# Fused channel stage, plain-sum merges, x scaled a step ahead and loads spread, in a two-sub-layer encoder kernel

## The chip, the cores and the metric

The kernel runs on 8 cores of one Trainium2 chip. Every core runs the same program on its own share of the rows; there is no exchange between cores. The time is the device time of the slowest core in microseconds (us). The time before is the median of three runs, 923.11 us (917.86, 923.11, 923.37).

## The reference

One encoder layer is run for one prompt of 2048 rows and for 8 running streams of 16 new rows each with a cache of 1024 rows, D = 1024, float32. Conditioning vectors give six modulation rows (shift, scale, gate; twice):

```python
sh1, sc1, g1, sh2, sc2, g2 = split(silu(c) @ w_mod + b_mod, 6)
proj = (rms_norm(x) * (1 + sc1) + sh1) @ w_in      # pool 256 | q 768 | k 768 | v 768 | forget 12
mix = concat([pool_mixer(u), attention(rms(q), rms(k), v, cumulated log forget)])
x = x + g1 * (mix @ w_out)
h2 = rms_norm(x) * (1 + sc2) + sh2
x = x + g2 * (square(relu(h2 @ w_up)) @ w_down)    # w_up 1024 x 4096, w_down 4096 x 1024
```

The attention has 12 heads of 64, is causal, and adds to each score the sum of the log forget gates between key and query. Outputs are x, the normed keys, the values, the log gates and the pool's last rows.

## The kernel before, in words

**Share of a core.** A core owns two of the sixteen 128-row tiles of the prompt, and one stream: 272 rows (ROWS). Activations of the channel stage lie turned, features on partitions, rows along the free axis. It computes keys and values of all sixteen tiles itself.

**Exactness.** TensorE multiplies in fp32r. Every factor x is split into hi (ScalarE copies x to fp32r) and lo (VectorE takes x − hi), and each product is three matmuls: hi·hi, hi·lo, lo·hi. So each weight tile passes load (SP's DMA queue), hi (ScalarE), lo (VectorE), and TensorE waits for lo.

**Stage `mixing`.** An opening makes modulation, queries and forget sums. Then a loop of 58 steps (i, each engine runs through the same steps by its own program) goes over NT = 51 key/value tiles, in blocks of four tiles, twelve blocks. A step projects one tile (L1800), evicts it with the norm (VectorE L1687), squares the keys (ScalarE L1563), norms them (roots on ScalarE, `ah`, `rh`, L1712 on VectorE), splits them (`t_ksplit`, ScalarE L1580 and VectorE L1714), turns them on TensorE (L1858) and copies them to `kT` (ScalarE L1557, two steps after the tile). From the end of a block on, four attention units of that block run one a step: scores (L1817, L1820), probabilities (VectorE L1728, ScalarE L1597), turning (L1832), values (L1847), and the sum into `O` (L1748). The next unit's queries and bias rows are loaded from ScalarE's DMA queue (L1532, L1535).

The tables EARLY, LATE and MODS say at which step each weight or x piece is split. In steps 0 to 3, 12 to 15, 24 to 27 and 36 to 39 two x pieces come in, and POOL multiplies each by 1 + scale (`scale`, L1438) before ScalarE and VectorE split it (L1522, L1627). POOL also copies the own keys out (`keep_own`) and the stream's keys (`keep_extra`), with DMAs of its own. In steps 32 to 46 "trips" run the stream's attention (kinds in TRIPS); their keys, forget rows and cache values are loaded in `stream_loads` by ScalarE's queue: in the trip "now" three pairs of values (L1089, L1090) and six rows (L1083), twelve DMAs in one go.

In steps 49, 53 and 57 (UNIT_AT_END) the parts of a head group are merged: weights from the maxima and sums (L1635 to L1652), then in two halves products and sums of the parts (`merge_half`, L1662 to L1672). The second half of merges 0 and 1 runs one step later. The merged heads are turned (`turn_mixed`, L1246) and split, and eight slices of the output projection follow (`project_out`, L1273).

**End of the stage.** For each of eight slices d VectorE adds residual and gate to give x2T (L136, L137), ScalarE squares it (L1312), VectorE sums the squares one by one (L1330), POOL makes h = x2T·(1 + scale) (L1342). The two first pieces of w_up are loaded when the first mixed rows are ready, and piece 0 is split by ScalarE and POOL (L1337). Then all semaphores are cleared and all engines meet at a barrier.

**Stage `channel_mixing`.** TensorE sums the squares over partitions with a matrix of ones (L2044); ScalarE takes the root (L1961), VectorE the reciprocal (L1997); VectorE and POOL multiply h by it (L2006, L1955), ScalarE adds the shift and makes h_hi (L1965), VectorE h_lo (L2003). The up loop goes over 32 column tiles f of 128, 24 matmuls 128x272 each (L2055); two tiles share one piece of w_up of 1 MB (L1971 hi, L2014 lo). ScalarE takes the relu from PSUM (L1983), VectorE squares (L2024), ScalarE and VectorE split the square (L1987, L2028). In ScalarE's order the next piece's split follows the relu of the odd tile. The down loop is 32 pieces of 24 matmuls (L2068).

## Time and profile before

| | us |
|---|---|
| median of three runs | 923.11 |
| the profiled execution | 919.85 |
| its span, core 6, the slowest | 918.1 |
| spans of cores 0 to 7 | 898.0, 910.8, 913.5, 901.2, 899.2, 910.9, 918.1, 898.4 |
| mean granted TensorE clock of the cores | 0.92 to 0.94 |
| busy on core 6: TensorE, VectorE, ScalarE, POOL | 795.4, 540.2, 411.3, 86.2 |

The rows come from core 6 unless a row's view says another. Times are from the start of the span. A row of the timeline gives start, duration, engine, line, operation with out<-in, shape and count, and in brackets how long the engine had been idle before it and what it waited for. PE is TensorE, DVE VectorE, ACT ScalarE; ACTq is ScalarE's queue issuing a DMA.

### The profile page before, as it was taken

The numbers are of one execution on the slowest core, as the hardware profiler recorded it, in microseconds if no ns is written. First come the engines' busy times: TensorE is split into PE (matmuls) and PEld (weight loads), VectorE is DVE, ScalarE is ACT, GpSimd is POOL, SyncE is SP. The second block draws the span as 40 slices with busy tenths as digits, with TensorE's granted clock in tenths as the row PEclk, the third lists the DMA queues.
The fourth block names the chain that finished last, engine by engine and source line by source line (L and its number), as shares of the span: only waits on it lengthen the run. The fifth ranks groups of instructions, "written<-read, shape, count | busy, mean of one in ns | idle before, by whom it ended". The sixth has DMA issues, their size and how long they took to land. (4 is left out here: it accounts for less than half of the span.)

```text
span 918.1 us, 15406 instructions; the slowest of 8 cores (898.0 to 918.1 us)
## 1 busy us (share of the span) xinstructions
PE 795.4 (87%) x5705; PEld 669.0 (73%) x5705; DVE 540.2 (59%) x1292; ACT 411.3 (45%) x914; POOL 86.2 (9%) x120
## 2 busy tenths in 40 slices
PE   2579666899997999899969999996587799999998
PEld 0357554568676877677747787885587799999998
DVE  0421458727567765666636765678784766664443
ACT  1332533515445654454525554663522555543331
POOL 0200122203150001100002000000005100000000
PEclk9989877879997999999989999999569799999999
DMA  8864823454343455676978857675810355545553
GB/s 251 262 215 170 221 79 128 114 148 133 95 120 92 132 160 162 169 199 175 233 185 203 237 140 232 170 210 131 247 49 1 106 174 180 197 141 174 176 177 104
DMA packets 69967, 149.02 MB, mean 162 GB/s; under 512 B 9878, under 2 KB 23879, under 8 KB 67717
## 3 DMA queue, kind: packets, MB, share of 16 engines
q1 hardware_dynamic: 48693, 116.09, 41.3%
q10 hardware_dynamic: 19792, 29.80, 13.9%
q0 software_dynamic: 1408, 2.15, 0.7%
q8 instruction: 46, 0.75, 0.3%
q14 instruction: 28, 0.23, 0.1%
HBM read 137.00 MB, written 11.00 MB: 161 GB/s over the span
## 5 line engine op out<-in xcount | busy, mean ns | idle before, releaser
L1800 PE MATMUL bank<-t_w_hi,t_x_hi 128*128 128x512 f32 x384 | 163.3, 425 | 0.0
L1800 PE MATMUL bank<-t_w_lo,t_x_hi 128*128 128x512 f32 x384 | 153.3, 399 | 0.0
L1800 PE MATMUL bank<-t_w_hi,t_x_lo 128*128 128x512 f32 x384 | 153.3, 399 | 0.0
L1800 PEld LDWEIGHTS bank<-t_w_hi,t_x_hi 128*128 128x128 f32 x384 | 74.6, 194 | 25.5 <-issue 7.1
L1800 PEld LDWEIGHTS bank<-t_w_hi,t_x_lo 128*128 128x128 f32 x384 | 74.1, 193 | 17.2
L1800 PEld LDWEIGHTS bank<-t_w_lo,t_x_hi 128*128 128x128 f32 x384 | 74.4, 194 | 13.4 <-issue 0.5
L1623 DVE TENSOR_TENSOR t_w_lo<-t_raw,t_w_hi 128x512 fp32r<-128x512 f32 x72 | 48.8, 693 | 48.9 <-ACT t_w_hi L1504 48.8
L2068 PE MATMUL c_ps_d<-c_a_lo,c_dn_hi 128*128 128x272 f32 x256 | 74.3, 290 | 0.0
L2068 PE MATMUL c_ps_d<-c_a_hi,c_dn_lo 128*128 128x272 f32 x256 | 73.8, 288 | 0.0
L2068 PE MATMUL c_ps_d<-c_a_hi,c_dn_hi 128*128 128x272 f32 x256 | 73.7, 288 | 0.0
L2018 DVE TENSOR_TENSOR c_dn_lo<-c_dn_raw,c_dn_hi 128x1024 fp32r<-128x1024 f32 x32 | 39.2, 1225 | 43.7 <-ACT c_dn_hi L1977 43.7
L1597 ACT ACTIVATE t_probs<-t_probs,least 128x128 f32<-128x128 f32 (+2 forms) x84 | 46.1, 551 | 34.3 <-DVE least L1728 32.8
L1580 ACT ACTIVATE t_ksplit<-t_kvn 128x256 fp32r<-128x256 f32 x48 | 20.0, 417 | 92.2 <-DVE t_kvn L1712 92.2
L1847 PE MATMUL bank<-t_v,t_pT 128*128 128x128 f32 x408 | 59.9, 295 | 0.9 <-DVE O L1748 0.9
L1977 ACT ACTIVATE c_dn_hi<-c_dn_raw 128x1024 fp32r<-128x1024 f32 x32 | 33.9, 1059 | 55.8 <-PE c_ps_d L2068 55.8
L1858 PE MATMUL bank<-ident_r,t_ksplit 128*128 128x128 f32 x192 | 23.8, 249 | 38.2 <-DVE t_ksplit L1714 38.2
L1858 PEld LDWEIGHTS bank<-ident_r,t_ksplit 128*128 128x128 f32 x192 | 21.4, 144 | 48.3 <-DVE t_ksplit L1714 44.0
L1847 PEld LDWEIGHTS bank<-t_v,t_pT 128*128 128x128 f32 x408 | 54.6, 208 | 1.1 <-DVE t_pT L1733 1.0
L1557 ACT ACTIVATE t_kT<-bank 128x512 fp32r<-128x512 f32 x48 | 28.5, 594 | 55.6 <-PE bank L1858 30.5
L1438 POOL TENSOR_TENSOR t_raw<-t_raw,modT 128x512 f32<-128x512 f32 x32 | 33.8, 1074 | 181.7 <-DMA t_raw<-in_xt 181.6
L1687 DVE SCALAR_TENSOR_TENSOR t_kvn<-bank,rstd,t_bias 128x512 f32<-128x512 f32 x48 | 35.8, 746 | 23.2 <-PE bank L1800 19.0
L2068 PEld LDWEIGHTS c_ps_d<-c_a_hi,c_dn_hi 128*128 128x128 f32 x256 | 48.3, 189 | 0.0
(359 smaller groups left out, 1890.6 us busy)
## 6 DMA issues: line engine op xcount, KB each, us to landing
t_raw<-in_w_kv SPq DMA_DIRECT2D x72, 256.0 KB, 4.2
t_raw<-in_w_mod SPq DMA_DIRECT2D x64, 256.0 KB, 4.9
up_raw<-in_w_up SPq DMA_DIRECT2D x16, 1024.0 KB, 5.3
c_dn_raw<-in_w_down SPq DMA_DIRECT2D x32, 512.0 KB, 4.3
t_brow<-brow ACTq DMA_DIRECT2D x46, 256.0 KB, 6.1
q_raw<-in_w_mod SPq DMA_DIRECT2D x16, 512.0 KB, 10.8
t_raw<-in_xt SPq DMA_DIRECT2D x32, 256.0 KB, 4.9
q_raw<-in_xt SPq DMA_DIRECT2D x14, 512.0 KB, 10.6
```

The source lines that it names most:

```text
L1438: pool.tensor_tensor(x, x, wide[:, 4 * item[2]:4 * item[2] + 4, :], ALU.mult).then_inc(S["scaled"], 1)
L1557: act.activation(kT[b % 2][:, :, s * P:(s + 1) * P], ps_kt, ACT.Copy).then_inc(S["kT_ready"], 1)
L1580: act.activation(ksplit[:, :, 0, :], by_head(kvn[n % 2][:, 0:GW]), ACT.Copy).then_inc(S["k_hi_ready"], 1)
L1597: act.activation(p, p, ACT.Exp, scale=-1.0, bias=least[:, piece, HG * g + h:HG * g + h + 1], accum_out=total[:, piece, HG * g + h:HG * g + ...
L1623: dve.tensor_tensor(w_at(w_lo, item), raw_of(item)[:], w_at(w_hi, item).bitcast(F32), ALU.subtract).then_inc(S["split_ready"], 1)
L1687: dve.scalar_tensor_tensor(kvn[n % 2][:], ps_kv[(i - 1) % 2][:], keep.rstd[:, 4 * q + s:4 * q + s + 1], bias[:, g, :], ALU.mult, ALU.add). ...
L1800: last = pe.matmul(ps_kv[i % 2][0:m, :], a, c[:, at, :], start=(k == 0 and j == 0), stop=(k == KT - 1 and j == 2))
L1847: last = pe.matmul(ps_o[:, n * P:(n + 1) * P], pT[u % 2][:, part, cols], v[(HG * b + s) % V_RING][:, h, :], start=(s == first and part == ...
L1858: last = pe.transpose(ps_kt[:, h, :], ksplit[:, h].rearrange("p a d -> p (a d)"), keep.ident_r[:])
L1977: act.activation(dn_hi[s % DB][:], dn_raw[s % DB][:], ACT.Copy).then_inc(S["dn_hi_ready"], 1)
L2018: dve.tensor_tensor(dn_lo[s % DB][:], dn_raw[s % DB][:], dn_hi[s % DB][:].bitcast(F32), ALU.subtract).then_inc(S["dn_ready"], 1)
L2068: last = pe.matmul(ps_d[d % 3][:, 0:ROWS], w[s % DB][:, i, :], x[:, f, :], start=(f == 0 and j == 0), stop=(f == FT - 1 and j == 2))
```

## The change

- **x:** POOL scales the x pieces of step i+1 in step i, ahead of keep_own and keep_extra; those of step 0 before the loop.
- **Loads:** the trips' loads are dealt out over more trips; values of half 0 at "new" 0, "new" 1 and "early" 0, of half 1 at "values" 0, "turned" 0 and "early" 1; the second half's rows three at "now" and three at "first".
- **Merges:** the parts shared by two tiles are weighted for each into a tile of its own (`shared`), so that all later instructions are plain sums; the second half of merge 0 runs at step NT+1 = 52 instead of 50, and its turning and split two steps later. The wait for `biased` moves from step NT+4 to NT+2.
- **Last keys:** at step NT the copy of the last keys' turned tile stands ahead of the splits of that step.
- **Channel stage fused into the same block:** no clearing, no barrier. h is split without norm or shift; two more columns hold the shift; VectorE multiplies the product by rms from PSUM, copies the two shift sums, and ScalarE takes the relu in two parts with those as bias. The split of the next w_up piece stands ahead of the relu. The squares are summed in a tree. up_raw waits for all scores. Both first pieces are split by ScalarE and VectorE.

```diff
+MERGE_END = [NT + 1, UNIT_AT_END[1] + 1, UNIT_AT_END[2]]
+VALUES_AT_0 = [("new", 0), ("new", 1), ("early", 0)]
+VALUES_AT_1 = [("values", 0), ("turned", 0), ("early", 1)]
...
             if kind == "now":
-                act.wait_ge(E["tripped"], 1)
                 act.wait_ge(x_out, 48 * len(X_ITEMS))
-                load_values(act, 0)
-                load_rows(act, 1)
-            if kind == "first":
-                act.wait_ge(E["tripped"], TRIP_NO[kind, g] + 1)
-                load_keys(act, g, 1)
...
+                load_rows(act, 1, range(3))
+            if (kind, g) == ("first", 0):
+                load_keys(act, 0, 1)
+                load_rows(act, 1, range(3, 6))
...
+            for n, pairs_at in enumerate((VALUES_AT_0, VALUES_AT_1)):
+                if (kind, g) in pairs_at:
+                    load_values(act, n, pairs_at.index((kind, g)))
...
+            scale(EARLY[0])
             for i in range(STEPS):
...
-                scale(EARLY[i])
+                if i + 1 < STEPS:
+                    scale(EARLY[i + 1])
...
+                if i == NT:
+                    keep_keys(key_tile(NT - 1))
                 split(LATE[i])
...
+                dve.tensor_tensor(shared[:].rearrange("p n (h d) -> p n h d", d=HD), piece(4, 3), wide(share[:, 0, 4:7, heads], 3), ALU.mult)
                 dve.tensor_tensor(piece(0, 1), piece(0, 1), wide(share[:, 0, 0:1, heads], 1), ALU.mult).then_inc(S["newton"], 1)
-                for k in range(3):
-                    dve.wait_ge(S["newton"], n + 1 + k)
-                    for a in range(2):
-                        done = dve.scalar_tensor_tensor(O[:, a, cols], O[:, 4 + k, cols], picks[:, a, k:k + 1], O[:, a, cols], ALU.mult, ALU.add)
...
+                dve.tensor_tensor(piece(1, 6), piece(1, 6), wide(share[:, 1, 1:7, heads], 6), ALU.mult).then_inc(S["newton"], 1)
+                dve.tensor_tensor(part(0, 1), part(0, 1), shared[:, 0:1, :], ALU.add)
...
+        def load_up(sp, s):
+            if s < 2:
+                sp.wait_ge(E["m_ready"], 2)
+                sp.wait_ge(S["scored"], UNITS)
...
+                for c, cols in conditions:
+                    scale = keep.part(4, c)[:, d:d + 1].broadcast_to([P, cols.stop - cols.start])
+                    pool.tensor_tensor(h[:, d, cols], x2T[:, d, cols], scale, ALU.mult)
+                pool.tensor_copy(h[:, d, ROWS:HC], keep.modT[:, 3 * KT + d, :]).then_inc(E["h_ready"], 1)
...
+            for f in range(FT):
+                if f % UP_G == UP_G - 1 and f // UP_G + 2 < UPS:
+                    up_high(act, f // UP_G + 2)
+                act.wait_ge(E["ps_out"], 2 * f + 2)
+                for cond, cols in conditions:
+                    last = act.activation(r[:, f % 2, cols], r[:, f % 2, cols], ACT.Relu, bias=shifted[:, f % 2, cond:cond + 1])
...
+                act.activation(a_hi[:, f, :], act_sq[:, f % 2, :], ACT.Copy).then_inc(E["m_hi_ready"], 1)
...
+                dve.tensor_copy(shifted[:, f % 2, :], ps_u[f % 3][:, ROWS:HC]).then_inc(E["ps_out"], 1)
+                dve.tensor_tensor(r[:, f % 2, :], ps_u[f % 3][:, 0:ROWS], rms[:], ALU.mult).then_inc(E["ps_out"], 1)
+                if f:
+                    a_low(f - 1)
+                if f % UP_G == UP_G - 1 and f // UP_G + 2 < UPS:
+                    up_low(dve, f // UP_G + 2)
...
+                dve.tensor_tensor(act_sq[:, f % 2, :], r[:, f % 2, :], r[:, f % 2, :], ALU.mult).then_inc(E["relu_squared"], 1)
...
+                        last = pe.matmul(ps_u[f % 3][:, 0:HC], w[s % 2][:, k, i * P:(i + 1) * P], x[:, k, :],
+                                         start=(k == 0 and j == 0), stop=(k == KT - 1 and j == 2))
...
+                if f == 0:
...
+                    pe.matmul(ps_n[:, 0:ROWS], ones[:], sum2[:], start=True, stop=True).then_inc(E["rms_chain"], 1)
```

## Rows read from the trace of the kernel before

**Rows 1.** The head of the profile page.
```profile
span 918.1 us, 15406 instructions; the slowest of 8 cores (898.0 to 918.1 us)
```

**Rows 2.** The chain of waits: start us, us, what, from the stage border.
```profile
718.78 99.03 PE c_ps_u L2055 x765
```

**Rows 3.** TensorE's waits: total us, times, longest us.
```profile
PE bank L1858 <- DVE t_ksplit L1714: 38.2, 12, 8.2
...
PE bank L1817 <- DMA t_qT<-qd: 6.7, 1, 6.7
PE c_ps_n L2044 <- DVE c_ones L1995: 5.9, 1, 5.9
PE c_ps_u L2055 <- DVE c_h_lo L2003: 5.4, 1, 5.4
```

**Rows 4.** Windows: PE, PEld, DVE, ACT, POOL busy (count), granted clock, DMA, GB/s.
```profile
276.00:288.00 12.00, 6.99 (x28) 5.76 (x29) 9.89 (x27) 6.15 (x18) 1.10 (x2) 0.57 0.47 109
```

**Rows 5.** Timeline, all engines, 266 to 284 us.
```profile
273.07 4.04 POOL L1438 TENSOR_TENSOR t_raw<-t_raw,modT 128x512 f32<-128x512 f32 x4
...
274.82 2.84 DVE L1627 TENSOR_TENSOR t_x_lo<-t_raw,t_x_hi 128x512 fp32r<-128x512 f32 x1 [4.20 <-ACT t_x_hi L1522]
...
278.11 0.68 DVE L1627 TENSOR_TENSOR t_x_lo<-t_raw,t_x_hi 128x512 fp32r<-128x512 f32 x1
...
281.01 0.75 PE L1858 MATMUL bank<-ident_r,t_ksplit 128*128 128x128 f32 x4 [7.44 <-DVE t_ksplit L1714]
```

**Rows 6.** VectorE's timeline, 128 to 170 us.
```profile
134.80 2.85 DVE L1627 TENSOR_TENSOR t_x_lo<-t_raw,t_x_hi 128x512 fp32r<-128x512 f32 x1 [2.60 <-ACT t_x_hi L1522]
```

**Rows 7.** Timelines of ScalarE and TensorE, 428 to 482 us.
```profile
436.35 0.60 ACT L1557 ACTIVATE t_kT<-bank 128x512 fp32r<-128x512 f32 x1 [4.87 <-issue]
...
474.22 0.60 ACT L1557 ACTIVATE t_kT<-bank 128x512 fp32r<-128x512 f32 x1 [12.99 <-issue]
...
478.72 0.75 PE L1858 MATMUL bank<-ident_r,t_ksplit 128*128 128x128 f32 x4 [8.05 <-DVE t_ksplit L1714]
```

**Rows 8.** The source view of line 1089, the value loads.
```profile
DMA to landing us min/median/max: 7.0/8.7/9.7
```

**Rows 9.** Timelines of ScalarE and TensorE, 628 to 660 us.
```profile
637.22 0.42 ACT L1563 ACTIVATE t_ksq<-t_kvn 128x256 f32<-128x256 f32 x1 [4.08 <-DVE t_kvn L1687]
...
646.35 0.60 ACT L1557 ACTIVATE t_kT<-bank 128x512 fp32r<-128x512 f32 x1
...
647.05 0.44 PE L1817 MATMUL bank<-t_kT,t_qT 128*128 128x128 f32 x1 [4.09 <-issue]
```

**Rows 10.** TensorE's timeline on core 4, 630 to 670 us.
```profile
652.87 0.48 PE L1817 MATMUL bank<-t_kT,t_qT 128*128 128x128 f32 x1 [10.98 <-DMA t_qT<-qd]
```

**Rows 11.** Timelines of POOL and ScalarE, 696 to 726 us.
```profile
700.62 7.45 POOL L1342 TENSOR_TENSOR h<-x2T,modT 128x256 f32<-128x256 f32 x16 [1.69 <-DVE x2T L137]
...
724.03 0.40 ACT L1983 ACTIVATE c_r<-c_ps_u 128x272 f32<-128x272 f32 x1 [0.37 <-PE c_ps_u L2055]
```

**Rows 12.** Groups by line, VectorE, 697 to 712 us: busy us, mean ns.
```profile
L1330 DVE TENSOR_TENSOR sum<-sum,sq 128x272 f32<-128x272 f32 x6 | 2.9, 486 | 0.0
```

**Rows 13.** Timelines of ScalarE and VectorE, 758 to 772 us.
```profile
757.61 1.91 ACT L1971 ACTIVATE c_up_hi<-up_raw 128x2048 fp32r<-128x2048 f32 x1
...
759.55 2.29 DVE L2014 TENSOR_TENSOR c_up_lo<-up_raw,c_up_hi 128x2048 fp32r<-128x2048 f32 x1 [1.36 <-ACT c_up_hi L1971]
...
761.76 0.44 DVE L2028 TENSOR_TENSOR c_a_lo<-c_a,c_a_hi 128x272 fp32r<-128x272 f32 x1
762.12 0.43 DVE L2024 TENSOR_TENSOR c_a<-c_r 128x272 f32<-128x272 f32 x1
...
763.67 1.91 ACT L1971 ACTIVATE up_hi<-up_raw 128x2048 fp32r<-128x2048 f32 x1
```

**Rows 14.** Groups by line and shape, 720 to 815 us: busy us, mean ns.
```profile
L1965 ACT ACTIVATE c_h_hi<-h,modT 128x256 fp32r<-128x256 f32 x3 | 1.5, 498 | 0.1
...
L1965 ACT ACTIVATE c_h_hi<-h,modT 128x16 fp32r<-128x16 f32 x3 | 0.9, 292 | 0.0
```

More of the change, by code:

```diff
@@ new lines, in up_high, with up_low @@
+        def up_high(act, s):
+            act.wait_ge(up_in[s % 2], 16 * (s // 2 + 1))
+            if s >= 2:
+                act.wait_ge(E["projected"], UP_FROM + UP_G * (s - 1))
+            act.activation(up_hi[s % 2][:], up_raw[s % 2][:], ACT.Copy).then_inc(S["hi_ready"], 1)
+        def up_low(dve, s):
+            dve.wait_ge(S["hi_ready"], up_split(s))
+            dve.tensor_tensor(up_lo[s % 2][:], up_raw[s % 2][:], up_hi[s % 2][:].bitcast(F32), ALU.subtract).then_inc(S["split_ready"], 1)
@@ L1335, in end_pool @@
-        def end_pool(pool):
-            pool.wait_ge(E["up_hi_ready"], 1)
-            pool.tensor_tensor(up_lo0[:], up_raw[0][:], up_hi0[:].bitcast(F32), ALU.subtract).then_inc(E["up_ready"], 1)
-            for d in range(KT):
-                pool.wait_ge(E["x2_ready"], d + 1)
-                for c, cols in ((0, slice(0, OWN)), (1, slice(OWN, ROWS))):
-                    scale = keep.part(4, c)[:, d:d + 1].broadcast_to([P, cols.stop - cols.start])
-                    pool.tensor_tensor(h2[:, d, cols], x2T[:, d, cols], scale, ALU.mult)
@@ L1423, in _ @@
                     load_first_units(UNIT_AT[i + 2])
-            load_up(sp)
+            for s in range(2):
+                load_up(sp, s)
             end_loads(sp)
-            sp.wait_ge(Q["stored"], STORED)
+            channel_sp(sp)
         @block.gpsimd
@@ L2074, in build @@
+            channel_pe(pe)
 def build(nc, t):
```

428 lines of the change are left out of this document (200 added, 228 removed).

## The prediction, made before the changed kernel ran

> **What bounds the kernel now.** I read the span first [rows 1]: 918.1 us on the slowest core, 20 us above the fastest, so the slowest core's own stalls count. The profiled execution took 919.85 us, 1.75 us around the span; it lies 3.3 us under the median of the runs shown, 923.11. The chain of waits [rows 2] says that from 718.78 us on there is nothing but matmuls: c_ps_u for 99.03 us, then c_ps_d. The chain goes no further back than the stage border, so the waits of TensorE come next [rows 3]. The largest line is the turning of keys, L1858, which waits for VectorE's t_ksplit 12 times, 38.2 us in all, 8.2 at the longest; the scores L1817 wait 6.7 us for queries, and the stage border costs 5.9 and 5.4 us. The windows [rows 4] show that a stall also costs clock: 276 to 288 us has a granted clock of 0.57, so some ten of the twelve us ran at the 1.2 GHz level, right behind a stall of TensorE; the same stands behind two more of the stalls below, whose rows are not repeated. Last I read the timelines around each stall, to see which instruction was late first [rows 5 to 11], and the up loop's own beat [rows 13].
>
> **x scaled a step ahead.** At 273.07 us POOL scales two x pieces back to back, 4.04 us, having first served keep_extra [rows 5]. ScalarE's x_hi and VectorE's x_lo wait for it, 4.20 us of the latter; and x_lo takes 2.84 us while POOL runs, where the second piece, after POOL has ended, takes 0.68 at 278.11. All of it lies ahead of t_ksplit, and TensorE sits idle 7.44 us until 281.01. With the first scale a step earlier the wait of 4.20 goes; the lengthening goes only if the second scale no longer meets x_lo, since its landing, not POOL, may set it. Gain: 4 us if only the wait goes, 7.4 plus 2 of the five us that ten us of half clock cost if everything goes (part of them TensorE would have waited anyway); I take 7. The same happens at 134.80 us, where x_lo takes 2.85 us [rows 6] and TensorE's longest wait of 8.2 us follows, but there VectorE is busy with the forget chain too: 1 to 6 us, I take 4. In the other steps POOL waits for x to land, and an earlier place gives nothing. What is queued behind the moved scale on POOL is keep_own, keep_extra and their DMAs; they feed output and the samples' rows, steps ahead of their use: 0. **Sum 11 (5 to 15).**
>
> **Loads spread.** In the step "now" ScalarE issues 12 DMAs with nothing between, and stands 12.99 us until its next ACTIVATE, t_kT at 474.22; t_ksplit is late by that, and TensorE waits 8.05 us [rows 7]. Afterwards no step issues more than four at a time. That this is absorbed is seen at 436.35: the ten DMAs of another step cost ScalarE 4.87 us [rows 7], and no wait of TensorE of even one us follows. So 8.05 goes, and about 3 us for the half-clock stretch behind it, which is like that of [rows 4]: 6 to 13, I take 11. Each DMA costs its issue wherever it stands, so ScalarE's total stays. The new wait: the last pair of the second half's values is issued two steps ahead of its use instead of four, and a value load takes 7.0 to 9.7 us to land [rows 8]; TensorE may wait between 0 and that spread, 2.7. I take 0.5, as only the slowest would be late. **Sum 10.5 (4 to 13).**
>
> **Merges, last keys, first weights of the up projection.** The second half of merge 0 leaves the step in which the last key tile is evicted for a step two later; its turning moves likewise. It is plain sums now: the six scalar_tensor_tensor and two adds of each half become six adds, one of them three tiles wide, and one product doubles in width. While the old half ran, ScalarE waited 4.08 us for the eviction behind it [rows 9]; by its widths the new one takes about as long, 3 to 4 us, and counts as unchanged. The copy of the last keys goes ahead of four weight splits and the rows behind them: it started at 646.35, and TensorE's score waited 4.09 us for it until 647.05 [rows 9]. So the score of the last block comes 4 us earlier by the copy and up to 4 by the merge. But VectorE then has the merge to do in these same steps, in which its evictions and probabilities follow each other closely; the projection out starts earlier by less than the sum. Third, the two 1 MB loads up_raw now wait for all scores. On core 4 they went out ahead of a unit's queries, and TensorE waited 10.98 us [rows 10]; on core 6 they went out later, and its wait of 6.72 us for queries [rows 3] was the merge. They still have the projection out to land in: 0. **Sum 5 (2 to 8) on the slowest core.**
>
> **Fused channel stage.** Barrier and clearing go; h is now x2·(1+scale) without the norm, the norm is multiplied into the product behind TensorE, and the shift rides as two more columns (274 for 272: 0.7 us over the loop at most). Call T0 POOL's start on the first projected slice, 700.62. Before, the first tile of up was read at 724.03 = T0+23.4 [rows 11], the second a beat of 3.03 later. Now POOL makes h: its 16 instructions of two a slice took 7.45 us [rows 11], 0.93 a slice, and a third, a copy of two columns, is added, between nothing and the 0.39 of a narrow one; I take 1.15 a slice, so h is whole at T0+9.2. Behind it ScalarE's copy, VectorE's h_lo, each about 0.44, and three matmuls: first tile T0+11, second, with the ones matmul between and some of it at half clock, about T0+18.4 (17 to 22), against 26.4. Gain 8 (4 to 9.5).
> The lower end is the two engines in each other's way. In the trace VectorE's x_lo took 2.84 us beside POOL [rows 5]; sum<-sum,sq beside the same POOL work as here took 0.49 [rows 12], little more than alone, and I lean to the latter as the same stretch. The Trainium skill, page "SBUF — State Buffer", section "Who interferes with whom", has it that a VectorE instruction with two SBUF inputs and a GpSimd instruction reading SBUF shut each other out for a whole instruction, which h_lo and the scale both are; by that a slice takes the two in turn, about 1.5 us, and the first tile comes near T0+13.8.
>
> **The up loop pays.** Before, a pair of tiles takes 6.06 us (up_hi at 757.61, the next at 763.67), and up_lo comes on time [rows 13]. Now the split of the next weights stands ahead in ScalarE's and VectorE's order, and both have more to do per tile. The ring for a pair: up_hi 1.91; up_lo 2.29; the square of the tile 0.44; the shift's copy and the next tile's product with rms, 0.1 and 0.44; its relu, now from SBUF in two parts with a bias (nearest [rows 14]: 0.50 and 0.29, overlapping to 0.7); its square 0.44; a_hi 0.44; then the next up_hi. The sum is 6.8; successive instructions of one engine overlap by 0.08 (up_lo from 759.55 for 2.29, the next at 761.76), so 6.6 [rows 13]. That is 0.55 over 6.06, for 14 pairs 7.7, less the slack of 1.9 us that a split has on its use (6.06 less 1.91 and 2.29): 5.8 us of new waiting, in TensorE's waits for up_lo at every second tile. If the handoffs overlap better than that: 0; at 0.4 more a pair: 11. With the columns 6.5. **Sum of the stage +1.5 (−7 to +9).** The down projection keeps its form: 0.
>
> **All together** 11 + 10.5 + 5 + 1.5 = 28 us off core 6, that is 892 of the profiled 919.85. The other cores have waits of the same kinds and start below it; where one of them gains less and ends last, I put down 1 us. Half of the 3.3 us to the median on top: **895 us**.
>
> **Rivals.**
> (a) *TensorE still sets the up loop.* For it: by the durations above VectorE is busy 5.1 us of a pair and ScalarE 4.2, so only the ring, not the load, holds them. Then 5.8 back: 889.
> (b) *Freed waits are taken up by the next.* t_ksplit was late 12 times; behind POOL's scale stands VectorE, busy in the same steps. If the second x piece still meets x_lo, the values are late, and VectorE sets the last steps so that the merge's move gives nothing, the gain is 4+1+8+0+1.5, about 14.5: 908. Against it: the largest two stalls each have one plain late instruction.
> (c) *The fused border is in its own way.* By VectorE and POOL in turns, as in x_lo's row, the first tile comes 3 us later, the norm with it: 898. The page named above is the rule for this.
> (d) *Slower: the ring of the up loop.* It is passed 14 times, and what a pair takes over 6.06 us is paid each time, less the 1.9 of slack once. Without any such waiting the time would be (a)'s 889; 8.6 us a pair gives the whole gain back (14 times 2.54, less 1.9, is 34), and at 9.4 the time is 889 + 45 = 934. For that each of the ring's seven handoffs must take 0.4 us more than I put down. For it: the copy, the product with rms and the relu from SBUF with a bias are shapes the loop of before doesn't have. Against it: a handoff there takes 0.03 us (757.61 plus 1.91 to 759.55).
> (e) *The change doesn't make the keys sooner*, as the evictions before set them: merge and copy give 0, 900.
>
> **Chances.** Forecast (889 to 901) 0.45, (a) 0.15, (b) 0.17, (c) 0.08, (d) 0.05, (e) 0.10. A measurement of this kernel tells about 1% from no change (9 us: below 914 or above 932). All of forecast, (a), (c) and (e), and most of (b), are faster; the rest of (b) and half of (d) are within 1%: faster 0.87, same 0.08, slower 0.05. The range runs from (a) with the terms' upper ends, 880, to (b) with its lower, 912.
>
> **What would show it.** Steps right: no TensorE wait of 7 us near 275 nor of 8 near 470, no 13 us hole in ScalarE, x_lo nowhere near 2.8; the last block's score 8 us earlier against its last key tile; nothing of 5 us between the projection out and c_ps_u; c_ps_u some 5 us longer, with waits of half a us for up_lo at every second tile. Wrong: t_ksplit waits of the same total at other places, or c_ps_u over 115 us.

## The result, and the profile after

The changed kernel took 910.88 us, the median of four runs (909.31 to 912.02); the kernel before, run beside it, took 920.50 (917.86 to 923.37). The ratio is 0.9894, 95% interval 0.985 to 0.9937. A second set of runs gave 0.9886 (0.9842 to 0.9931). So some 10 us came of the 28 predicted. In the table of the experiments, ratios compare undisturbed runs alone; where a median stands above what its ratio gives, disturbed runs are in it.

The profiled execution of after took 912.02 us. The head of its page:

```profile
span 910.2 us, 15443 instructions; the slowest of 8 cores (896.2 to 910.2 us)
```

Now core 2 ends last. Core 6, on which the prediction was worked out, fell from 918.1 us to 902.8, that is by 15.3; the mean of the eight cores from 906.2 to 901.7, and in the second profile of the same kernel to 897.5. What a part is worth must therefore be read over all cores, stage by stage. I took each core's timeline, marked the starts of the 48 evictions of key tiles on VectorE (numbered 0 to 47) and the first and last matmul of the projections out, up and down, and took the mean of the eight cores:

| stage, us | before | after | after, second profile |
|---|---|---|---|
| start to eviction 0 | 139.2 | 136.2 | 135.7 |
| evictions 0 to 3 | 36.9 | 35.6 | 35.6 |
| 3 to 4 | 22.3 | 26.5 | 26.1 |
| 4 to 12 | 83.1 | 79.8 | 80.0 |
| 12 to 30 | 170.5 | 171.9 | 171.7 |
| 30 to 31 | 18.5 | 9.5 | 9.5 |
| 31 to 32 | 7.7 | 12.9 | 11.9 |
| 32 to 45 | 122.2 | 124.2 | 122.2 |
| 45 to 47 | 24.3 | 19.5 | 19.5 |
| 47 to projection out | 42.5 | 42.4 | 42.2 |
| projection out | 25.8 | 26.2 | 26.1 |
| its end to end of up | 112.6 | 112.7 | 112.7 |
| down, and the rest | 100.6 | 104.3 | 104.3 |

A difference of two us in 12 to 30 or 32 to 45 is scatter: the two profiles of the change differ by 2.0 in 32 to 45, and versions below with the same code in 12 to 30 take 169.7 to 172.5 us there. The other rows repeat within 1.0 us, and each gain has its loss beside it: 0 to 12 against the step 3 to 4, step 30 against step 31, and the stage border against the down projection.

TensorE's waits on core 6 of after (total us, times, longest us), beside [rows 3]:

```profile
PE bank L2035 <- DVE t_ksplit L1890: 17.6, 8, 5.5
PE bank L1269 <- DVE modT L122: 6.9, 1, 6.9
PE bank L1495 <- DVE h_lo L1427: 3.1, 4, 0.9
PE bank L105 <- DMA t_raw<-in_w_mod: 3.0, 2, 2.5
PE bank L1515 <- DVE c_dn_lo L1452: 2.4, 2, 1.3
PE bank L1495 <- DVE c_up_lo L1378: 1.1, 5, 0.2
PE bank L1495 <- DVE up_lo L1378: 0.9, 4, 0.2
```

The waits for t_ksplit fell by 20.6 us here, near the 23.7 of the three stalls that the prediction spoke of; the span of this core fell by 15.3 and the time of the kernel by some 10. So waits that go are not time that goes. The timelines show where it went. First the two places of x (start us, us, engine, line, what; in brackets the idle time before and who ended it):

```profile
149.09 0.75 PE L2035 MATMUL bank<-ident_r,t_ksplit 128*128 128x128 f32 x4 [5.48 <-DVE t_ksplit L1890]
...
264.10 2.47 DVE L1875 TENSOR_SCALAR vh<-ssh 128x4 f32<-128x4 f32 x1
264.48 2.05 POOL L1605 TENSOR_TENSOR t_raw<-t_raw,modT 128x512 f32<-128x512 f32 x2
...
269.39 0.75 PE L2035 MATMUL bank<-ident_r,t_ksplit 128*128 128x128 f32 x4 [4.42 <-DVE t_ksplit L1890]
```

At the place of [rows 5] x_lo no longer waits for POOL. But POOL now scales the x of the *next* step while VectorE works on the chain to this step's keys, and a tensor_scalar of four columns takes 2.47 us instead of 0.17. TensorE's wait goes from 7.44 to 4.42 only. At 149 us the wait goes from 8.2 to 5.48.

Now ScalarE and TensorE around the loads:

```profile
459.81 0.34 ACTq L1103 DMA_DIRECT2D s_keys<-in_ckT  x1
...
462.05 3.79 ACTq L1107 DMA_DIRECT2D s_logits<-nfs  x2
465.94 0.60 ACT L1713 ACTIVATE t_kT<-bank 128x512 fp32r<-128x512 f32 x1 [5.09 <-issue]
...
470.20 0.61 PE L105 MATMUL bank<-t_raw,cT 128*2 128x128 f32 x8 [2.51 <-DMA t_raw<-in_w_mod]
```

The hole of 12.99 us [rows 7] is gone. In its place the step "first", one later, issues the load of keys and three loads of rows, and has a hole of 5.09. TensorE's wait of 2.51 us there is not for ScalarE, though: it is for a piece of w_mod, and behind it TensorE runs at half clock (a granted clock of 0.50 from 470 to 475 us, the 1.2 GHz level). In the two profiles of the change the step 31 to 32 takes 8.8 to 9.8 us on the four cores where TensorE has no such wait of 0.8 us or more, and 10.2 to 16.0 on the other twelve; before it took 7.3 to 8.3. The end of the stream, and the merge's turning at its new place:

```profile
638.67 0.16 DVE L122 TENSOR_TENSOR modT<-bank,bmT 128x8 f32<-128x8 f32 x1
638.89 1.11 PE L1269 MATMUL bank<-ident,O 128*128 128x128 f32 x4 [6.93 <-DVE modT L122]
```

And the channel stage: the border, the beat of the up loop, and the start of down.

```profile
681.74 0.79 POOL L1367 TENSOR_TENSOR h<-x2T,modT 128x256 f32<-128x256 f32 x2
...
688.82 0.99 POOL L1367 TENSOR_TENSOR h<-x2T,modT 128x256 f32<-128x256 f32 x2 [0.41 <-DVE x2T L137]
688.90 0.83 DVE L1427 TENSOR_TENSOR h_lo<-h,h_hi 128x274 fp32r<-128x274 f32 x1 [0.17 <-ACT h_hi L1391]
...
694.61 0.43 PE L1495 MATMUL bank<-h_hi,up_lo 128*128 128x274 f32 x1
...
696.42 1.28 PE L1502 MATMUL bank<-sum,ones 128*128 128x272 f32 x2 [1.38 <-DVE sum L1439]
...
702.50 0.16 DVE L1459 COPY c_shifted<-bank 128x2 f32<-128x2 f32 x1 [0.40 <-PE bank L1495]
...
739.77 0.40 PE L1495 MATMUL bank<-h_hi,c_up_hi 128*128 128x274 f32 x1 [0.20 <-DVE c_up_lo L1378]
...
746.36 0.40 PE L1495 MATMUL bank<-h_hi,up_hi 128*128 128x274 f32 x1 [0.22 <-DVE up_lo L1378]
...
803.15 0.36 PE L1515 MATMUL bank<-c_a_hi,c_dn_hi 128*128 128x272 f32 x1 [1.30 <-DVE c_dn_lo L1452]
...
807.46 0.36 PE L1515 MATMUL bank<-c_a_hi,c_dn_hi 128*128 128x272 f32 x1 [1.05 <-DVE c_dn_lo L1452]
```

A slice of the border takes 1.53 us (687.29, then 688.82, of POOL's first instruction), with POOL's 0.99 and h_lo's 0.83 in turns. A pair of tiles of up takes 6.59 us (739.77 to 746.36), with a small wait at each pair; the ring is there, as predicted, though only from about the twelfth tile on: before it a pair takes 6.11 to 6.2. The down projection has two waits that the prediction does not have. Behind its last matmul POOL clears the semaphores, in after and in before:

```profile
L2100 POOLq EVENT_SEMAPHORE_RANGE_CLEAR  x1: 854/854/854, 901.6 to 901.6; - x1
```

```profile
L2093 POOLq EVENT_SEMAPHORE_RANGE_CLEAR  x2: 174/514/853, 709.5 to 917.6; - x2
```

The long clearing (0.85 us) that stood at the border before, at 709.5, now stands at the end, where 0.17 stood. So most of the 0.9 us that the end is longer is the clearing, moved and not gone.

### The profile page after: what moved, and what is told of

It reads as the page before. It is cut to its first block, busy times and chain, and to the rows that moved or that the text cites. A ratio compares the mean times of both kernels' runs of the same rounds, so it can differ in the third digit from the quotient of the medians.

```text
span 910.2 us, 15443 instructions; the slowest of 8 cores (896.2 to 910.2 us)
## 1 busy us (share of the span) xinstructions
PE 796.8 (88%) x5705; PEld 668.1 (73%) x5705; DVE 549.3 (60%) x1324; ACT 418.2 (46%) x938; POOL 82.4 (9%) x124
## 4 chain that ended last, share of the span: by engine, by line
PE 49%; DVE 20%; ACT 13%; issue 7%; DMA 7%; SPq 2%; ACTq 1%; POOL 1%; DVEq 0%; POOLq 0%
PE bank L1977 19%; PE bank L1515 10%; PE bank L944 3%; PE bank L2024 3%; DMA t_raw<-in_w_mod 2%; PE bank L1296 2%; ACT c_r L1407 2%; DMA q_raw<-in_w_mod 2%; DVE t_w_lo L1797 2%; DMA qd<-O 2%; DVE c_a L1468 2%; PE bank L105 2%; ACT up_hi L1374 1%; ACT c_up_hi L1374 1%; DVE t_x_lo L1801 1%
## 5 line engine op out<-in xcount | busy, mean ns | idle before, releaser
L1515 PE MATMUL bank<-c_a_hi,c_dn_hi 128*128 128x272 f32 x256 | 74.3, 290 | 2.4 <-DVE c_dn_lo L1452 2.4
L1515 PE MATMUL bank<-c_a_hi,c_dn_lo 128*128 128x272 f32 x256 | 74.1, 289 | 0.0
L1515 PE MATMUL bank<-c_a_lo,c_dn_hi 128*128 128x272 f32 x256 | 73.7, 288 | 0.0
L1605 POOL TENSOR_TENSOR t_raw<-t_raw,modT 128x512 f32<-128x512 f32 x32 | 36.6, 1166 | 173.0 <-DMA t_raw<-in_xt 173.0
L1515 PEld LDWEIGHTS bank<-c_a_hi,c_dn_hi 128*128 128x128 f32 x256 | 48.2, 188 | 2.7 <-issue 2.7
L1515 PEld LDWEIGHTS bank<-c_a_lo,c_dn_hi 128*128 128x128 f32 x256 | 48.3, 189 | 0.0
L1515 PEld LDWEIGHTS bank<-c_a_hi,c_dn_lo 128*128 128x128 f32 x256 | 48.2, 188 | 0.0
```

The costliest lines, as they stand in the source:

```text
L1515: last = pe.matmul(ps_d[d % 3][:, 0:ROWS], w[s % DB][:, i, :], x[:, f, :], start=(f == 0 and j == 0), stop=(f == FT - 1 and j == 2))
L1605: pool.tensor_tensor(x, x, wide[:, 4 * item[2]:4 * item[2] + 4, :], ALU.mult).then_inc(S["scaled"], 1)
```

## The experiments

Each is the changed kernel with one edit, or several joined. "Mean" is the mean span of the eight cores in its profile.

| kernel | median us (lowest to highest) | ratio to before (95%) | mean us |
|---|---|---|---|
| change, again (e5) | 907.08 (903.92 to 909.04) | 0.9886 (0.9842 to 0.9931) | 897.5 |
| e1 x in its own step | 909.64 (908.05 to 925.61) | 0.9926 (0.9894 to 0.9958) | 900.8 |
| e2 loads bunched | 909.93 (905.06 to 911.85) | 0.9937 (0.9911 to 0.9963) | 900.4 |
| e3 h without POOL | 902.89 (902.10 to 904.62) | 0.9875 (0.9852 to 0.9897) | 893.4 |
| e4 split in halves | 897.41 (895.56 to 899.05) | 0.9808 (0.9785 to 0.9831) | 888.9 |
| e6 merge back | 906.94 (905.29 to 910.96) | 0.9898 (0.9837 to 0.9959) | 897.9 |
| e7 matmuls ahead of keys | 911.99 (904.73 to 918.59) | 0.9871 (0.9817 to 0.9926) | 897.1 |
| e8 matmuls at the end | 909.32 (906.96 to 953.50) | 0.9886 (0.9831 to 0.9942) | 898.3 |
| e9 rows at once | 901.57 (899.97 to 905.98) | 0.981 (0.9736 to 0.9884) | 895.1 |
| e10 x behind the keys | 900.58 (895.39 to 959.97) | 0.9759 (0.9672 to 0.9845) | 886.9 |
| e11 = e3 + e4 | 897.47 (896.39 to 898.29) | 0.9753 (0.9674 to 0.9833) | 887.5 |
| e12 = e3 + e4 + e9 + e10 | 896.79 (882.69 to 909.65) | 0.9625 (0.9508 to 0.9742) | 875.5 |
| e13 matmuls in the waits | 906.40 (902.03 to 925.15) | 0.9881 (0.9835 to 0.9927) | 889.6 |
| e14 = e12 + e13 | 883.90 (881.35 to 896.87) | 0.9633 (0.9599 to 0.9666) | 873.1 |
| e15 = e12 again | 888.68 (882.19 to 936.04) | 0.9691 (0.9621 to 0.9761) | 877.8 |

### x a step ahead: undone, and behind the keys

```diff
-            scale(EARLY[0])
...
-                if i + 1 < STEPS:
-                    scale(EARLY[i + 1])
+                scale(EARLY[i])
```

> The changed kernel with x scaled in its own step again, nothing else undone. In the changed kernel the two t_ksplit waits at the first key tile and near 270 us are 5.5 and 4.4 us instead of 8.1 and 7.4, but the step between the fourth and fifth key tile takes 26.5 us instead of 21.5 on seven of eight cores, with 10 us of half clock in it. Theory 1 (the shorter waits are given back as half clock): undone, the waits are 8.1 and 7.4 again, that step is back at 21.5, and the time is that of the changed kernel within 2 us, ratio to before 0.988 to 0.992. Rival (x ahead is worth its 5.7 us of waits, and the long step has another cause, such as the run): the long step stays at 26.5 and the time is 5 to 6 us more, ratio 0.995 to 0.997.

Against the change's second profile: the opening 138.6 (135.7), evictions 0 to 3 37.1 (35.6), 3 to 4 22.6 (26.1), 4 to 12 83.0 (80.0); together 3.9 us longer (3.1 against the first profile). The mean span does not show it: 3.3 longer than in the second profile, 0.9 shorter than in the first. So by its stages scaling ahead gains 3 to 4 us, not 11: it wins 7.4 and gives 3.5 back in a single step. The opening's part is no accident of one profile: it takes 138.6 and 139.2 us in the two kernels that scale in the same step, and 135.0 to 137.3 in all the others.

```diff
+                n = key_tile(i - 1)
                 if i + 1 < STEPS:
+                    if n is not None and i > 6 and any(item[0] == "x" for item in EARLY[i + 1]):
+                        pool.wait_ge(S["k_lo_ready"], n + 1)
                     scale(EARLY[i + 1])
-                n = key_tile(i - 1)
```

> The changed kernel with POOL's scaling of the x pieces of blocks two to four held until VectorE has written t_ksplit of its step. In the changed kernel a scaling of 2.05 us lies beside the key chain near 264 us, where a tensor_scalar of 0.17 us takes 2.47, and TensorE waits 4.4 us. Theory 1 (POOL and VectorE shut each other out there): the wait falls to about 2 us, the eight steps from the fifth to the thirteenth key tile take 78 instead of 80 us, 2 us less in all. Rival (the scaled pieces are then late for the next step's split): the wait moves there, 0 to 2 us more.

Evictions 4 to 12 take 75.2 us for 80.0, and 12 to 24 take 108.8 for 112.3: 8.3 us in all, for the 2 expected. Core 6, around the second place:

```profile
263.68 0.17 DVE L1877 TENSOR_SCALAR vh<-ssh 128x4 f32<-128x4 f32 x1
...
266.67 0.53 PE L2037 MATMUL bank<-ident_r,t_ksplit 128*128 128x128 f32 x4 [0.85 <-DVE t_ksplit L1892]
266.70 2.04 POOL L1605 TENSOR_TENSOR t_raw<-t_raw,modT 128x512 f32<-128x512 f32 x2 [2.37 <-DVE t_ksplit L1892]
```

POOL's work starts when the keys are split; vh takes 0.17 us again and TensorE's wait is 0.85 instead of 4.42. So it was POOL's place in time beside VectorE that held the gain back. In steps 12 to 24 the earlier place gave nothing (112.3 us before and in the change), as predicted, but a place behind the keys gives 3.5. The Trainium skill, page "SBUF — State Buffer", section "Who interferes with whom", names tensor_scalar among the VectorE operations that can take the ports shared with GpSimd, and the trace agrees, 2.47 us against 0.17. It also says that whoever issues first holds them; by the recorded starts (264.10 before 264.48) that would be VectorE, and VectorE it was that took longer; so the recorded starts do not bear that out, and the trace shows no other sign of which went first.

### The clock in the first key tiles

Behind the wait at 149 us the step 3 to 4 takes 26 us on all cores, where before seven of eight took 21.4 to 22.8. The granted clock tells the two apart. In the change TensorE is at half clock twice on every core: some 10 to 20 us behind eviction 0, and again from 37 us behind it until 47 to 51, which is in step 3 to 4. Ahead of the second stretch stands a gap of 1.54 us, on core 6:

```profile
173.38 0.40 PE L1056 MATMUL bank<-q_band_a,O 128*64 128x128 f32 x2 [1.55 <-DVE O L888]
```

Before, the second stretch of seven cores began 23 to 27 us behind eviction 0 and was over by 34, within the first three tiles; these take 36.8 us on six of the seven and 37.9 on one. Only core 6 had the gap of 1.54 us and the stretch from 37 us on, and it alone took 27.2 us for the step; core 0 had a gap of 0.97 there and no such stretch. So the step's loss goes with where the stretch at half clock falls, and what stands right ahead of that is the gap, not the wait at 149 us, 24 us earlier. I put matmuls of 128x128 on no data of use ahead of the turning of keys, 60 in step 2, and 40 (e7) or 16 (e13) in a later one.

```diff
                 if key_tile(i - 1) is not None:
+                    if i in WARM_AT:
+                        pe.wait_ge(S["evicted"], i)
+                        for _ in range(WARM_AT[i]):
+                            pe.matmul(ps_kv[(i + 1) % 2][:, 0:P], keep.ident_r[:], keep.ident_r[:], start=True, stop=True)
                     turn_keys(key_tile(i - 1))
...
+WARM_AT = {2: 60, 4: 40}     (e7)
+WARM_AT = {2: 60, 3: 16}     (e13)
```

> The changed kernel with 60 extra matmuls of 128x128 on the identity before the turning of the first key tile and 40 two steps later, written to a bank that is begun anew afterwards; nothing of the computation changes. Theory 1 (what x ahead gains is lost to the 1.2 GHz level that follows the short stalls): the two half-clock stretches of 10 us near 148 and 176 us shrink or go, the step of 26.5 us falls to 21 to 22, and the time is 5 to 8 us less, ratio 0.982 to 0.986. Rival (VectorE's chain, not TensorE's clock, sets these steps): the clock rises and the steps stay, less than 1 us.

Inconclusive: step 3 to 4 stayed at 26.4. The forty stood where TensorE had nothing to wait for and took 4.5 us themselves, as much as the clock gave back.

> The changed kernel with extra matmuls of 128x128 on the identity only where TensorE waits: 60 before the turning of the first key tile, 16 before that of the second; nothing of the computation changes. From the first to the fifth key tile the changed kernel takes 61.7 us and the kernel before 59.2, with two stretches of 10 us at half clock. If the clock takes the gain: those stretches shrink, the 61.7 fall to 57 to 58, and the time is 4 us less. If VectorE's chain takes it: 61 to 62 whatever the clock, within 1 us.

Step 3 to 4 takes 22.2 us in the mean. On seven cores the four tiles take 57.0 to 58.1 us, and their one stretch at half clock lies 23 to 31 us behind eviction 0; on core 2, which had another from 37 us on, 61.2; means of the change 61.7 and 62.1, before 59.2. Windows of e13 at the same place of the program (columns as in [rows 4]; core 2 reaches it 8 us later), core 1 and then core 2:

```profile
155.00:167.00 12.00, 12.00 (x61) 8.61 (x59) 9.38 (x26) 5.90 (x15) 3.17 (x6) 0.78 0.49 133
167.00:179.00 12.00, 12.00 (x69) 7.62 (x68) 4.21 (x12) 4.02 (x12) 0.24 (x1) 1.00 0.40 116
```

```profile
163.00:175.00 12.00, 10.74 (x60) 7.79 (x59) 9.63 (x27) 5.54 (x14) 3.48 (x7) 0.89 0.48 129
175.00:187.00 12.00, 12.00 (x49) 7.55 (x49) 3.52 (x11) 3.67 (x11) 0.00 (x0) 0.57 0.43 116
```

In the second window both cores have TensorE busy all the time; one does it at 1.00 and one at 0.57. What differs is the window ahead: core 1 had no gap, core 2 lacked 1.26 us. So the extra 4 us of the step are clock. Of the time, e13's interval overlaps that of the change: as a whole run it settles nothing.

### The loads

```diff
             if kind == "now":
...
-                load_rows(act, 1, range(3))
-            if (kind, g) == ("first", 0):
-                load_keys(act, 0, 1)
-                load_rows(act, 1, range(3, 6))
+                for a in range(PAIRS):
+                    load_values(act, 0, a)
+                load_rows(act, 1, range(HS))
```

> The changed kernel with the trips' loads in their old bunches. Theory 1 (spreading takes 8.9 us out of one step and puts 6.4 into the next, where w_mod pieces land late beside the keys and rows and the clock halves): undone, the two steps take 18.4 and 7.7 us again instead of 9.5 and 14.1, and the time is 2 to 3 us above the changed kernel, ratio 0.992 to 0.994. Rival (the spreading was worth the whole stall of 8 us and the other losses lie elsewhere): 8 us more, ratio 0.997 to 1.0.

With the loads as before the change, 30 to 31 takes 17.9 us (9.5) and 31 to 32 takes 7.8 (11.9): spreading wins 8.4, and 4.1 to 5.0 come back a step later. The mean span is 2.9 us longer than in the second profile of the change, 1.3 shorter than in the first.

```diff
-                load_rows(act, 1, range(3))
+                load_rows(act, 1, range(HS))
             if (kind, g) == ("first", 0):
                 load_keys(act, 0, 1)
-                load_rows(act, 1, range(3, 6))
```

> The changed kernel with all six forget rows of the second half loaded at the trip 'now', so that the trip 'first' loads its keys alone. In the changed kernel the step after the keys and three rows takes 12 to 14 us, where it took 7.7 before the change, with ScalarE held 5 us by its DMAs and TensorE waiting for w_mod pieces. Theory 1 (ScalarE's queue in that one step makes it): the step falls to 8 to 9 us, the step before it stays near 9.5, and the time is 3 us less, ratio 0.985. Rival (the DMA engines are full there, over 0.9 busy in the windows, and the pieces come late whoever issues what): the step stays at 11 to 12 or its loss moves one step, less than 1 us.

30 to 31 takes 10.3 us and 31 to 32 takes 7.9. ScalarE on core 6:

```profile
452.44 3.70 ACTq L1106 DMA_DIRECT2D s_logits<-nfs  x6
456.24 0.60 ACT L1712 ACTIVATE t_kT<-bank 128x512 fp32r<-128x512 f32 x1 [3.98 <-issue]
...
462.37 0.34 ACTq L1102 DMA_DIRECT2D s_keys<-in_ckT  x1
```

Six loads of rows in the step "now" cost 3.70 us where two in the step "first", behind the load of keys, cost 3.79. What makes an issue dear stays open. That the load of keys stands ahead of it in the queue is not enough: before, six rows right behind such a load took 3.44 us, on core 6:

```profile
432.02 0.75 ACTq L1079 DMA_DIRECT2D s_keys<-in_ckT  x1
...
432.80 3.44 ACTq L1083 DMA_DIRECT2D s_logits<-nfs  x6
```

For TensorE another number counts. The two pieces of w_mod that go out just ahead of the keys, in the change and then in e9, on core 6:

```profile
DMA to landing us min/median/max: 6.0/8.3/10.7
```

```profile
DMA to landing us min/median/max: 4.0/4.1/4.3
```

TensorE's wait for them is gone in e9, on all eight cores none of 0.8 us is left, and the clock in the step stays at 1.00. So what came back in step 31 is in the main a late w_mod and the half clock behind it. The rival, that the pieces come late whoever issues what, falls, since the step is at 7.9; that the rows, sent out beside w_mod, hold it up in the DMA engines is not separated from ScalarE's queue by any run.

### The merge's place

```diff
-MERGE_END = [NT + 1, UNIT_AT_END[1] + 1, UNIT_AT_END[2]]
+MERGE_END = [UNIT_AT_END[0] + 1, UNIT_AT_END[1] + 1, UNIT_AT_END[2]]
```

Its turning and the wait for the biases move back with it; the plain sums and the early copy of the keys stay.

> The changed kernel with the second half of merge 0, its turning and the wait for the last modulation rows back in their old steps; the plain sums and the early copy of the last keys stay. Theory 1 (VectorE sets the last steps, so a merge costs its 3.3 us wherever it stands after step 48): the last two evictions come 3.5 us later (24 us for the last three tiles instead of 19.5) and the projection out follows 3 to 5 us sooner (38 to 39 us after the last eviction instead of 42), the wait of 5 to 7 us for the last modulation rows goes, and the time is within 2 us of the changed kernel. Rival (the move is worth the 4 us that the key tiles gain): 3 to 4 us more.

From eviction 45 to the projection out: 66.8 us before, 61.7 in the change, 23.0 + 39.7 = 62.7 here. Of the 5 us gained, 4 come without the move, by the early copy of the keys and the plain sums together, and 1 with it.

The new wait of 6.93 us at 638.89 stands behind work of VectorE that fills these steps anyway. To see whether TensorE or its clock matters there, 12 matmuls of 128x512 without use were added to each of the last steps:

```diff
+            def warm(n):
+                for _ in range(n):
+                    pe.matmul(bank[0][:, 0:W], keep.ident_r[:], kT[1][:, 0, 0:W], start=True, stop=True)
```

> The changed kernel with twelve extra matmuls of 128x512 in each of steps 52 to 57, in three groups of four, written to a bank that the projection out begins anew; nothing of the computation changes. In the changed kernel the clock stands at its lower level for 41 us around these steps. Theory 1 (VectorE sets these steps, so TensorE's clock matters only where the projection out begins): the projection out starts at most 2 us sooner and its first 5 us run at full clock, 2 to 4 us less in all. Rival (each score, turning and value product lies on the path at half clock): 6 to 10 us less. Second rival (the extra matmuls are in the way): 0 to 5 us more.

Windows of core 6, after and then e8:

```profile
640.00:660.00 20.00, 14.03 (x65) 13.15 (x64) 16.42 (x49) 7.58 (x21) 0.00 (x0) 0.50 0.50 180
```

```profile
640.00:660.00 20.00, 19.52 (x112) 16.82 (x111) 15.91 (x48) 7.46 (x22) 0.00 (x0) 0.93 0.44 161
```

The clock rises from 0.50 to 0.93, and VectorE's busy time stays at 16 of 20 us. The stage takes 3 us more, the projection out behind it 1.7 less: no gain, where 2 to 4 us were expected. VectorE sets these steps.

### The channel stage

First h without POOL: ScalarE scales and rounds in one instruction, VectorE takes the rest from x2 directly, and the shift's columns are copied once.

```diff
-                    pool.tensor_tensor(h[:, d, cols], x2T[:, d, cols], scale, ALU.mult)
-                pool.tensor_copy(h[:, d, ROWS:HC], keep.modT[:, 3 * KT + d, :]).then_inc(E["h_ready"], 1)
...
-                act.activation(h_hi[:, d, :], h[:, d, :], ACT.Copy).then_inc(E["m_hi_ready"], 1)
+                    last = act.activation(h_hi[:, d, cols], x2T[:, d, cols], ACT.Copy, scale=keep.part(4, c)[:, d:d + 1])
...
-                dve.tensor_tensor(h_lo[:, d, :], h[:, d, :], h_hi[:, d, :].bitcast(F32), ALU.subtract).then_inc(E["m_ready"], 1)
+                    last = dve.scalar_tensor_tensor(h_lo[:, d, cols], x2T[:, d, cols], keep.part(4, c)[:, d:d + 1], h_hi[:, d, cols].bitcast(F32),
+                                                    ALU.mult, ALU.subtract)
```

> The changed kernel with h_hi made by ScalarE straight from x2T with the scale as its factor, and h_lo by VectorE as x2T times scale less h_hi; POOL only makes the ones. In the changed kernel a slice of h takes 1.53 us, POOL's two scalings and VectorE's h_lo (0.83 instead of 0.45) in turns. Theory 1 (the turns of POOL and VectorE set the pace): a slice takes 1.1 us, the first up tile ends 3 to 4 us earlier after the projection out, and the time is 3 us less, ratio 0.985 to 0.987. Rival (ScalarE's square and two copies set the pace at 1.25, or the sum of squares and the reciprocal come last anyway): 0 to 2 us.

VectorE on core 6:

```profile
684.22 0.62 DVE L1427 SCALAR_TENSOR_TENSOR h_lo<-x2T,modT,h_hi 128x256 fp32r<-128x256 f32 x2
...
685.39 0.63 DVE L1427 SCALAR_TENSOR_TENSOR h_lo<-x2T,modT,h_hi 128x256 fp32r<-128x256 f32 x2
```

A slice takes 1.17 us (684.22 to 685.39) instead of 1.53, though VectorE has more to do in it; the stage falls from 112.7 to 110.2. The time does not settle it, as the interval overlaps that of the change.

Then the weights' split in halves, one half in every tile, instead of a whole split leading every second tile:

```diff
-            act.activation(up_hi[s % 2][:], up_raw[s % 2][:], ACT.Copy).then_inc(S["hi_ready"], 1)
+            act.activation(up_hi[s % 2][:, half_k(half), :], up_raw[s % 2][:, half_k(half), :], ACT.Copy).then_inc(S["hi_ready"], 1)
...
-                if f % UP_G == UP_G - 1 and f // UP_G + 2 < UPS:
-                    up_low(dve, f // UP_G + 2)
+                if f and (f - 1) // UP_G + 2 < UPS:
+                    up_low(dve, (f - 1) // UP_G + 2, (f - 1) % UP_G)
```

> The changed kernel with each piece of w_up split in two halves of four slices, one half per tile instead of one piece per two tiles. Theory 1 (the ring of split, square, product, relu sets the up loop: 6.57 us a pair, TensorE waits 0.5 at every second tile, and the first two w_down splits are late by 1.6 and 1.3): the ring of a tile is 2.95 us, under the 3.05 of TensorE, so a pair takes 6.1, the two waits of the down loop shrink, and the time is 6 to 8 us less, ratio 0.981 to 0.984. Rival (VectorE's load or the handoffs, not the order, set it): a pair stays at 6.4 to 6.6 and the time moves less than 2 us.

```profile
PE bank L1500 <- DVE h_lo L1431: 2.7, 4, 1.0
...
PE bank L1520 <- DVE c_dn_lo L1457: 0.6, 1, 0.6
```

```profile
720.72 1.22 DVE L1380 TENSOR_TENSOR up_lo<-up_raw,up_hi 128x1024 fp32r<-128x1024 f32 x1 [0.51 <-ACT up_hi L1375]
...
723.74 1.23 DVE L1380 TENSOR_TENSOR up_lo<-up_raw,up_hi 128x1024 fp32r<-128x1024 f32 x1 [0.50 <-ACT up_hi L1375]
```

The first fence is TensorE's waits, the second VectorE's timeline, both of core 6. The waits for up_lo are gone. VectorE's halves come 3.02 us apart here (720.72 to 723.74); by the starts of TensorE's matmuls a tile takes 3.07 us and a pair 6.13. Up falls from 112.7 to 108.0, down from 99.7 to 97.6, where one wait of 0.6 us is left of 2.4. Together 6.7 us, and the runs have an interval wholly below that of the change.

> The split of w_up in halves and h without POOL together, all else as changed. Alone they took 4.7 and 2.5 us out of the stretch from the end of the projection out to the end of the up loop, and the halves 2.1 out of the down loop. If they are two separate losses: 112.7 falls to 105.5, the down loop to 97.6, the time is 2 to 3 us under the halves alone, ratio 0.977 to 0.979. If the first tile and the ring share a cause, such as the reciprocal coming last: 108, and no less than the halves alone, ratio 0.981.

Up takes 105.3 us: the two losses are separate, 4.7 and 2.5 to 2.8. The time does not show the second one, as the intervals of e4 and e11 overlap.

### All four, and again

> All four together: the w_up split in halves, h without POOL, the six rows at once, and the x scaling behind t_ksplit. If each is worth what its own run shows: ratio 0.971 to 0.976, some 5 us under the one with halves and no POOL. If the rows and the x scaling give nothing: 0.977 to 0.979.

> The version with all four edits (w_up split in halves, h without POOL, the six rows at once, x scaled behind t_ksplit) and the extra matmuls of the run before it. If the clock takes the first gain: 4 us under the version without them. If not: the same within 1 us.

> The version with all four edits once more, in five rounds. By its stages (875.5 us mean over cores, against 897.5 to 901.7 for the change as it was): ratio to before 0.962 to 0.970. If its first time was a lucky chip: 0.972 to 0.979.

The four edits keep their worth together: evictions 4 to 12 take 75.2 us, 31 to 32 7.6, up 105.1, down 97.7. The singles sum to about 29 us of mean span (e11 12, e10 13, e9 4.5, against 899.6, the mean of the two profiles of the change), and together they give 23, near the 21 or so that the stages of the singles add up to; the rest of the 29 is scatter of other stages. The version with extra matmuls, e14, has the lowest median, at 0.9633 (0.9599 to 0.9666) of the time before, and so beats both kernels; whether its extra matmuls help the run is not settled, as its interval overlaps e15's. On the stage they do: evictions 0 to 4 take 58.7 us for e15's 61.5. The waits of e14 on core 6:

```profile
PE bank L2044 <- DVE t_ksplit L1899: 7.4, 5, 2.9
```

From 38.2 us in twelve waits [rows 3] to 7.4 in five.

## Why the prediction was wrong, step by step

Its sum was 11 + 10.5 + 5 + 1.5 = 28. By the stages, means of eight cores, it came to about 3.5 + 4 + 5 − 3.8 = 8.7, for which the spans give 4.5 and 8.7.

**x a step ahead: 11 predicted, 3.5 measured.** The step that failed is the choice of 7 out of 4 to 7.4 plus clock: the lengthening of VectorE's work beside POOL did not go, it moved from x_lo to vh. The prediction named the condition ("only if the second scale no longer meets x_lo") and looked only at x_lo; every VectorE instruction of the key chain counts, and e10 shows 8.3 us in it. At the first place the 4 us taken were read from a wait. The opening and the first three tiles did give 4 to 5 us, but 4 go again in the step 3 to 4, where the second stretch at half clock now lies on all eight cores, as it did before on core 6 alone. What moves that stretch stays open; e13 shows that without it the step takes 21.4 to 22.2 us.

**Loads: 10.5 predicted, 4 measured.** The 8 us wait went as read. What failed is "no step issues more than four at a time", priced by ten DMAs that cost 4.87 us [rows 7]: four DMAs cost 5.09 where one of them was the load of keys, and "each DMA costs its issue wherever it stands" does not hold, as a load of rows takes 0.6 us on average in e9 and 1.9 in the change. The prediction also counted only what ScalarE's queue pays. Most of the 4 to 5 us that came back is TensorE's wait for a piece of w_mod that lands late beside these loads, and the half clock behind it; e9 moves three issues and gets 3 to 4 us back. The 0.5 us for late values was not seen as a wait.

**Merges and keys: 5 predicted, 5 measured.** Here the working held, with the limit that it named, VectorE in the last steps (e8): the last key tile comes 4.8 us sooner, the first score of its block 3.2 us sooner behind it (7.4 us for 10.6), and of these 8 us 5 reach the projection out. The move itself, though, is worth 1 us only; and the wait of 6.93 us for modT is one that the prediction lacked, hidden by VectorE.

**Channel stage: +1.5 predicted, −3.8 measured.** The border gave 5.6 us, not 8: from the end of the projection out to the start of the third tile of up it is 21.9 us before and 16.3 after, means of eight cores. On core 6, with T0 at 681.74, the last matmul of the first tile starts at 694.61 and ends near T0+13.3, for T0+11, and the second tile is read at 702.50, T0+20.8, for T0+18.4. So the whole miss stands in the first tile: VectorE and POOL take turns, and a slice takes 1.53 us for 1.15. This was rival (c), at 0.08; the row it was weighed against, sum<-sum,sq at 0.49 [rows 12], misled, and the row of x_lo [rows 5] was the right one. The rule of the Trainium skill, page "SBUF — State Buffer", section "Who interferes with whom", that such a pair shuts each other out, agrees with the 0.83 us of h_lo here. The prediction's estimate by that page, 1.5 us a slice and T0+13.8, came nearer than the one it went by.

The ring was predicted well: 6.6 us a pair, measured 6.57 to 6.6. From the third tile on the loop is 5.7 us longer, for 6.5: 4.5 of it goes with e4's halves, for 5.8, since the wait begins only at about the twelfth tile; 1.2 stays, for 0.7, as a tile of 274 columns takes TensorE 3.07 us and one of 272 3.03. In TensorE's rows the waits for up_lo are 0.2 us each, not half a us. "The down projection keeps its form: 0" failed: 2.8 us, of which two waits for c_dn_lo make 2.4, since the first splits of its weights hang in the same ring; e4 wins back 2.0 of it. "Barrier and clearing go" held for the border alone: the clearing moved behind the last matmul, where the end is 0.9 us longer.

**One core.** The sum was taken off core 6, with 1 us for the others. Core 6 fell by 15.3, the slowest core by 7.9 to 10.8. Part of core 6's excess was its own (its opening took 143.8 us, the mean 139.2; its step 3 to 4 27.2, most others 21.4), and no change could win it on all.

**Rivals.** (b), 908, is nearest in time, and its mechanism, freed waits taken up by the next, is what happened in steps 3, 10 and 31. That its number is so near is in part luck: of the three causes it named, x_lo met again and late values did not come, vh and w_mod came in their place; the merge, which it had at nothing, gave 5 us, and the channel stage, which it had at +1.5, took 3.8. (a), an up loop set by TensorE, falls: e4 makes it so by an edit. (d) falls: a pair at 6.59, far from 8.6. (e) falls: 5 us came.

## What to carry to other kernels

Before a piece of work is moved, look at what the other engine does at the place it moves *to*: POOL beside VectorE cost as much there as at the old place (2.3 us on vh, 2.2 on x_lo), and a wait on "keys split" ahead of POOL's work won 8 us. Where loads are moved, ask which transfers they will travel beside and which of those TensorE waits for; the count of issues told neither their price nor that. Where one split leads every second tile, halves in every tile make the ring shorter than the beat and cost nothing.

## What the runs showed of the hardware

- A VectorE tensor_scalar on 128x4 took 2.47 us beside two POOL multiplications of 128x512, and 0.17 without; h_lo on 128x274 took 0.83 beside POOL, and 0.45 in its last instance, when POOL had ended.
- TensorE, busy without a gap in both cases, ran the same 12 us of the program at a granted clock of 1.00 on one core and 0.57 on another; ahead of it the second core had a gap of 1.25 us and the first none. Matmuls without use, placed in its waits, took the four first key tiles from 61.7 to a mean of 57.9 us; where VectorE set the beat, a clock of 0.93 instead of 0.50 gave nothing (e8).
- Issuing six loads of rows on ScalarE's queue took 3.44 us behind a load of keys in the kernel before and 3.70 without one in e9; two took 3.79 in the change. A piece of w_mod that went out beside such loads landed after 10.7 us in the change and 4.3 in e9.
- POOL's clearing of semaphores took 0.85 us at one place and 0.17 at another.
